# Loading an expert's two up-and-gate chunks as one 4 MB transfer

### What does this kernel compute?

```python
def expert_block(args):
    xb, e = args                      # a block of tokens and its expert
    return (jax.nn.silu(xb @ w1[e]) * (xb @ w3[e])) @ w2[e]

# w1, w3: (32, 1024, 512); w2: (32, 512, 1024)
idx, wts = _route(t, w_router, router_bias)       # two experts for each token
y_rows = yb[dest] * wts                           # block outputs, back in token order
out = zeros.at[tok].add(y_rows)
```

### What does the change do?

The host lays a unit's `wa` and `wb` rows side by side, so one partition's row of both is 32 KB long. In slots 0 and 1 SyncE now issues one transfer of 4 MB for both, when all up products of the slot's unit are done; the semaphore `wa_free` is gone. It counts on one semaphore, and TensorE waits for it once, before the first up matmul of the unit. The three loads ahead of the loop and all loads of slot 2 stay two transfers of 2 MB, with rows of 16 KB.

```diff
-        weights = (wa, wb, w2)
+        weights = (w13[:, :, 0:UNIT], w13[:, :, UNIT:2 * UNIT], w2)
...
+        def chosen_pair(j, e):
+
+            sp.dma_start(ering[:, j, 0:2, :], w13[bass.ds(e, 1), :, :].rearrange("a p (k n) -> (a p) k n", k=2)).then_inc(w_in[j][0], 16)
...
-                    for k in range(3):
-
-                        if k < 2:
-                            sp.wait_ge(w13_free if j == SLOTS - 1 else (wa_free, h_full[0])[k], i * SLOTS + j + 1)
-                        else:
-                            sp.wait_ge(y_full[0], i * SLOTS + j + 1)
-                        chosen(j, k, e)
+                    if j == SLOTS - 1:
+                        sp.wait_ge(w13_free, i * SLOTS + j + 1)
+                        chosen(j, 0, e)
+                        chosen(j, 1, e)
+                    else:
+                        sp.wait_ge(h_full[0], i * SLOTS + j + 1)
+                        chosen_pair(j, e)
+                    sp.wait_ge(y_full[0], i * SLOTS + j + 1)
+                    chosen(j, 2, e)
...
             for k in range(KD):
-                if k % 4 == 0:
+                single = j == SLOTS - 1 or (isinstance(arrived_at, int) and arrived_at == 16)
+                if k % 4 == 0 and (k == 0 or single):
                     pe.wait_ge(w_in[j][k // 4], arrived_at)
...
-                    if h == 0 and k == 3 and c == 1:
-                        ins.then_inc(wa_free, 1)
...
-    w13 = _np.stack([w1, w3], axis=5).reshape(NE, 2, P, UNIT)
+    w13 = _np.stack([w1, w3], axis=5).reshape(NE, 2, P, UNIT).transpose(0, 2, 1, 3).reshape(NE, P, 2 * UNIT)
```

More of the change, by code:

```diff
@@ L318, in settle, with build @@
             self.last = None
-def build(nc, xT, ctxT, adaw, stream, consts, cossin, dft, cols, rows, wv, wrt, umap, wa, wb, w2, h2d, ybuf, csd, gfin, out):
+def build(nc, xT, ctxT, adaw, stream, consts, cossin, dft, cols, rows, wv, wrt, umap, w13, w2, h2d, ybuf, csd, gfin, out):
     ctx = ExitStack()
@@ L499, in build @@
     wv_in, macc_ready, sum_ready = sem("wv_in"), sem("macc_ready"), sem("sum_ready")
-    wa_free = sem("wa_free")
     dve_c, act_c, pool_c = sem("dve_chain"), sem("act_chain"), sem("pool_chain")
@@ L2470 @@
     w1, w3 = [a[x][0].reshape(NE, 2, 4, P, 2, S // 2).transpose(0, 1, 3, 2, 4, 5) for x in ("moe_w1", "moe_w3")]
-    w13 = _np.stack([w1, w3], axis=5).reshape(NE, 2, P, UNIT)
+    w13 = _np.stack([w1, w3], axis=5).reshape(NE, 2, P, UNIT).transpose(0, 2, 1, 3).reshape(NE, P, 2 * UNIT)
     ins = {"xT": xT, "ctxT": ctxT, "adaw": ada[:4], "stream": stream, "consts": consts, "cossin": cossin, "dft": dft, "cols": cols,
-           "rows": rows, "wv": _np.concatenate([chan(v, KD), chan(dt, KD)], axis=2), "wrt": chan(a["w_router"], KD), "umap": umap, "wa": w13[:, 0], "wb": w13[:, 1], "w2": w2,
+           "rows": rows, "wv": _np.concatenate([chan(v, KD), chan(dt, KD)], axis=2), "wrt": chan(a["w_router"], KD), "umap": umap, "w13": w13, "w2": w2,
            "gfin": _np.broadcast_to(a["final_norm_w"][None, :], (P, D))}
```

### What did one profiled run look like?

The page is one execution under the profiler, slowest core; times in us unless marked ns, Lnnn a source line. Parts: engine busy times, 40 slices in busy tenths (PEclk is TensorE's granted clock), DMA queues, the critical chain, the costliest instruction groups (busy, mean ns, idle before and its releaser), DMA issues.

```text
span 1124.7 us, 16336 instructions
## 1 busy us (share of the span) xinstructions
PE 1072.2 (95%) x5795; PEld 684.5 (61%) x5795; DVE 563.6 (50%) x1007; ACT 321.2 (29%) x563; POOL 175.3 (16%) x255
## 2 busy tenths in 40 slices
PE   6999999999999999999999998999999999978986
PEld 4788888888777777877888775333333333322333
DVE  4777777667776778776644547121111121111214
ACT  4543222226544654533533342000000000000003
POOL 0000020001110324452000100222121121211220
PEclk9999999999999999999999999999999999999999
DMA  9522756540111222332222889999999999999975
GB/s 383 209 94 83 282 175 242 207 169 20 57 57 57 77 75 95 113 113 88 100 94 77 335 338 349 417 422 423 425 425 423 424 424 426 427 426 423 424 312 232
DMA packets 41995, 279.52 MB, mean 249 GB/s; under 512 B 7802, under 2 KB 8186, under 8 KB 30144
## 3 DMA queue, kind: packets, MB, share of 16 engines
q1 hardware_dynamic: 34496, 264.68, 58.6%
q0 software_dynamic: 7424, 13.80, 3.5%
HBM read 273.84 MB, written 13.40 MB: 255 GB/s over the span
## 4 chain that ended last, share of the span: by engine, by line
PE 77%; DMA 14%; DVE 5%; ACT 2%; issue 2%; SPq 0%; POOL 0%; DVEq 0%; POOLq 0%; ACTq 0%
PE psum L719 73%; DMA ering<-in_wb 6%; DMA ering<-in_wa 4%; PE psum L1069 2%; PE psum L735 1%; DMA gat<-expert_rows 1%; DMA xr<-token_rows,tabt 1%; DMA Hx<-in_xT 1%; PE psum L759 1%; DMA xr<-token_rows,idx 1%; DVE ring_lo L1601 0%; DVE amx L1888 0%; DVE sc L1877 0%; DVE orow L2202 0%; ACT hcx L1287 0%
## 5 line engine op out<-in xcount | busy, mean ns | idle before, releaser
L719 PE MATMUL psum<-ering,xs 128*64 128x512 f32 x1056 | 238.4, 603 | 17.4 <-DMA ering<-in_wa 7.8
L719 PE MATMUL psum<-Hhi,ring_hi 128*128 128x512 f32 x472 | 188.1, 399 | 0.2
L719 PE MATMUL psum<-Hlo,ring_hi 128*128 128x512 f32 x472 | 185.4, 393 | 0.2 <-DVE Hlo L1601 0.2
L719 PE MATMUL psum<-Hhi,ring_lo 128*128 128x512 f32 x472 | 183.4, 391 | 0.0
L719 PEld LDWEIGHTS psum<-ering,xs 128*64 128x64 f32 x1056 | 74.8, 138 | 160.0 <-issue 144.0
L1601 DVE TENSOR_TENSOR ring_lo<-ring,ring_hi 128x1024 fp32r<-128x1024 f32 x87 | 107.0, 1230 | 100.0 <-ACT ring_hi L1287 98.6
L1601 DVE TENSOR_TENSOR sg<-sg,psum 128x256 f32<-128x256 f32 x66 | 27.8, 421 | 238.8 <-ACT sg L1287 237.7
L719 PE MATMUL psum<-ering,at 128*64 128x512 f32 x528 | 119.5, 598 | 2.6 <-ACT at L1287 2.5
L1287 ACT ACTIVATE ring_hi<-ring 128x1024 fp32r<-128x1024 f32 x87 | 92.2, 1060 | 68.3 <-DMA ring<-in_stream 43.1
L719 PEld LDWEIGHTS psum<-Hhi,ring_hi 128*128 128x128 f32 x472 | 88.9, 188 | 20.2 <-issue 1.0
L719 PEld LDWEIGHTS psum<-Hhi,ring_lo 128*128 128x128 f32 x472 | 88.6, 188 | 19.7
(11 more groups left out here) (358 smaller groups left out, 1417.5 us busy)
## 6 DMA issues: line engine op xcount, KB each, us to landing
ering<-in_w SPq DMA_DIRECT2D x28, 2048.0 KB, 20.6
ering<-in_wb SPq DMA_DIRECT2D x28, 2048.0 KB, 26.7
ering<-in_wa SPq DMA_DIRECT2D x28, 2048.0 KB, 22.0
ring<-in_stream SPq DMA_DIRECT2D x87, 512.0 KB, 4.1
ada_ring<-in_stream SPq DMA_DIRECT2D x32, 512.0 KB, 3.6
ada<-in_adaw SPq DMA_DIRECT2D x4, 2048.0 KB, 10.3
Am<-decay_rows POOLq DMA_DIRECT2D x8, 512.0 KB, 4.3
gat<-expert_rows SPq DMA_DIRECT2D x4, 1024.0 KB, 7.9
```

The costliest lines, as they stand in the source:

```text
L719: return nc.tensor.matmul(out, lhsT, rhs, start=start, stop=stop)
```

### What were the times without the change?

| what | before |
|---|---|
| time, median of 3 runs (lowest to highest) | 1128.29 us (1127.4 to 1129.03) |
| the profiled execution: its time / its span | 1126.53 us / 1124.7 us |
| TensorE matmul, busy share of the span | 95% |
| VectorE / ScalarE / GpSimd, busy share | 50% / 29% / 16% |
| granted TensorE clock, mean of the span | 0.994 |
| bytes moved by the hardware DMA queue | 264.68 MB |
| loads of `wa` / `wb` / `w2`, each 2 MB | 28 / 28 / 28 |
| first and last up matmul that reads `ering` | 689.9 us / 1092.3 us |

### Faster or slower?

The edit cost 0.55% of the run time.

| | before | after |
|---|---|---|
| time, median of 16 runs each | 1127.33 us (1124.98 to 1129.58) | 1134.11 us (1129.06 to 1137.31) |
| ratio, 95% interval | | 1.0055 (1.0044 to 1.0067) |
| the profiled execution: its time / its span | 1126.53 us / 1124.7 us | 1134.62 us / 1132.8 us |

The changed kernel is slower by 0.55%, 6 to 7 us. One execution of it took 1546 us at a granted clock of 0.654; it counts in the median and is left out of the range and the ratio.

What follows compares the result with a forecast made beforehand. The prediction took the weight transfers, at about 424 GB/s, to set the expert stage's pace. Summing +1 us at the start, 0 to +1 at the last wait and perhaps -1, it gave 1128.9 us, between 1125.5 and 1132.5.

Steps and rivals of the forecast that it cites:

- "0 to 1 us" for idle time at the start: At the expert stage's first two reloads: releasing the buffer later leaves the load queue idle for only 0 to 1 us.
- behind the last landing of the chain, at 1026 us, TensorE runs on alone: At the stage's end: after slot 2's last awaited chunk, 1026.3 us, TensorE runs on alone; end moves 0 to 1 us.
- The way to slower: Mid-stage: longer rows delay small gathers and scatters, TensorE reaches slot 2's last chunk 4 us late, 1132 us; slower by over 0.2%: 0.23.
- the one wait: Units in slots 0 and 1: TensorE waits for both chunks, starts 5.2 us later, ends 3.5 us later; that just fits.
- The hoped-for gain in rate: Expert-stage loads: longer rows could raise the rate by half a per cent over 330 us, 1.6 us back.

### Why was the prediction wrong?

The prediction was no change, 1128.9 us, between 1125.5 and 1132.5. Measured were 1134.1 against 1127.3 us, 0.55% slower.

- **Main cause: delays at the two ends of the expert stage, from rows of 32 KB at its start and from the last unit's pair at its end.** GpSimd's gathers and scatters use the same engines as the weight loads, and they land later the longer the loads' rows are: gathers took 6.9 and 8.3 us in the median beside rows of 8 and 16 KB, and 9.2 where the pairs have rows of 32 KB. It is the row and not the size of the transfer: with 4 MB transfers of 16 KB rows it was 8.3 us. At the start, the gather that TensorE waits for landed in 11.57 instead of 9.46 us. TensorE waited 2.86 instead of 0.75 us for it, ran the next 16 matmul records in 5.35 instead of 3.65 us at a granted clock of 0.68, came 3.8 us late to unit 3, and so released slot 2 late; the load queue, which had nothing else left, fell to 305 instead of 400 GB/s in 730 to 740 us, and every later load came some 3 us late. With pairs for the first two reloaded units alone the kernel took 1131.5 against 1127.3 us; with all 17 pairs, but rows of 16 KB, nothing was lost there. At the end, with a pair for the last unit alone, it took 1130.2 us. The two make 7.0 us; the whole change measured 6.8.
- **The step that failed was "0 to 1 us" for idle time at the start.** It asked only whether the queue was still full when the first two reloads went out, 3 us later than before. That part was right: the later release by itself gave a ratio of 0.9995. What it left out is that the queue was next to empty once more, some 35 us on, when the load of slot 2 was issued (727.0 us, ten microseconds after the load before it, with the rate at 400 GB/s in the ten microseconds from 730); TensorE's 3.8 us there went into the loads. That term measured 4.2 us.
- **The second step that failed: that behind the last landing of the chain, at 1026 us, TensorE runs on alone.** In the kernel before it does, but with hardly any slack: it began the last unit at 1085.90 us, and that unit's second chunk landed at 1087.74 us, so one wait for both chunks must stop it. With rows of 16 KB in every pair it does: TensorE waits 1.88 us for the last unit's pair, and with that one unit's chunks apart the time goes from 1131.3 to 1127.1 us, the same as before the change. With rows of 32 KB, the scatter ahead of the last units takes 11.7 instead of 8 us, VectorE and through it TensorE wait for it, and TensorE is too late to see the landing. So putting the rows alone back to 16 KB does not mend this end. It was given 0 to 1 us; a pair at the last unit alone measured 2.8.
- **The way to slower was named but put in the wrong place.** The prediction had the long rows hold back the gathers, with TensorE 4 us late at the last chunk of slot 2 in the middle of the stage, and 1132 us. Gathers there were indeed slow, 9.3 us, and TensorE waited up to 2.2 us for one; but with 14 pairs left in the middle and both ends as before, the ratio is 0.9999. While loads set the pace, TensorE's losses end at its next wait for a load. That covers the one wait too, as the prediction had it: with pairs it made TensorE stand nearly 8 us at unit 21, and at the second chunk of unit 23 TensorE still had to wait 0.75 us, so this cost nothing.
- **The hoped-for gain in rate did not come.** The half per cent had no row behind it, and from 745 to 1025 us the loads moved 424 GB/s against 425. The Trainium skill ("DMA: Bandwidth & Descriptors", section Bandwidth) asks for transfers of at least 1 MiB for three quarters of the peak and has 425 GB/s for 16 MB (issued from GpSimd); here transfers of 2 MB, queued one behind another, already moved 425.

For the cause, the Trainium skill ("DMA: Bandwidth & Descriptors", section Queues, rings and completion order) says that a DMA engine takes turns between its queues and changes only after a whole packet. The landing times of the gathers beside the three row lengths agree with it. The profiles count a row of a load as one packet: cutting the rows of all 84 weight loads from 16 to 8 KB raised the packets of the hardware queue from 34496 to 45248, by 84 times 128. That the turns are taken per row was not shown by itself; that the row length sets the landing time was.

Not settled: how the loss at the end divides between the long rows and the one wait, since no run has 32 KB rows there without the one wait. And of the 3 to 4 us that the last unit's pair costs with rows of 16 KB, the trace shows 1.9 as a wait, in an execution quicker than the median.

### What carries over to other kernels?

Before a transfer is made longer, look at what small transfers share its engines and when one of them is awaited: at the start of a stage, where the queue is shallow, a late gather turns into a gap in the loads that stays to the end. Ask of a stage with one limit which stretches have slack and which have none; delays of 8 us in the middle were free here, and delays of 2 us at either end were paid in full, with a slower clock on top when the long rows made them. Before two chunks get one wait, compare when the second lands with when the first is used, in the last unit above all. A row length is a trade: 8 KB gave quicker gathers (6.9 us) but 1.4% less rate, 32 KB slower gathers and no gain in rate.

### What did the runs show of the hardware?

- A gather of token rows took 6.9 us beside loads with rows of 8 KB, 8.3 beside 16 KB and 9.2 where 4 MB loads had rows of 32 KB, at nearly the same load rate (419, 425 and 424 GB/s).
- Behind waits of 2.86 and 2.88 us the next group of matmuls ran at a lower granted clock: 16 records that take 3.65 us took 5.35 us, and the granted clock over each of the two groups was 0.68, so they ran in part at the lower of the two levels (1.2 instead of 2.4 GHz). The length of the wait does not decide it alone: in the kernel before, a group behind a wait of 1.96 us took 5.31 us, and one behind a wait of 2.11 us took the usual 3.65.
